# A decoder layer with expert retrieval: nine places for expert rows and two buffers for streamed weights, where there were eight and three

**Trace summary.** The page is one execution under the profiler, slowest core; times in us unless marked ns, Lnnn a source line. Parts: engine busy times, 40 slices in busy tenths (PEclk is TensorE's granted clock), DMA queues, the critical chain, the costliest instruction groups (busy, mean ns, idle before and its releaser), DMA issues.

```text
span 1608.2 us, 12639 instructions
## 1 busy us (share of the span) xinstructions
PE 1332.6 (83%) x3672; PEld 649.3 (40%) x3672; DVE 1093.8 (68%) x2439; ACT 662.8 (41%) x1692; POOL 609.2 (38%) x529
## 2 busy tenths in 40 slices
PE   8998998988767799887777898897767888788775
PEld 3445455444333345443333444443333333333332
DVE  0226888777877767766767777776777766677754
ACT  0342333394333567532433585543433433333322
POOL 0002433444344344434344334443444434344431
PEclk9999999999888999999899899999898999999999
DMA  8456999999999999999999999999999999999994
GB/s 278 176 171 242 410 409 400 383 420 414 408 413 415 415 421 412 419 416 409 398 415 412 401 410 364 395 415 412 408 416 416 400 418 417 417 422 420 421 410 205
DMA packets 128309, 620.11 MB, mean 386 GB/s; under 512 B 11872, under 2 KB 45680, under 8 KB 62576
## 3 DMA queue, kind: packets, MB, share of 16 engines
q0 software_dynamic: 73728, 536.90, 81.2%
q1 hardware_dynamic: 54512, 82.41, 14.5%
HBM read 617.17 MB, written 2.10 MB: 385 GB/s over the span
## 4 chain that ended last, share of the span: by engine, by line
PE 41%; DMA 38%; ACT 10%; DVE 6%; issue 3%; POOL 2%; SPq 0%; POOLq 0%; DVEq 0%; ACTq 0%
DMA ring<-in_experts_dram,idx 38%; PE bank L809 22%; PE bank L778 3%; DVE ring L1275 3%; PE bank L585 3%; PE bank L614 3%; PE bank L616 2%; ACT L1032 2%; PE bank L582 2%; ACT small L1036 2%; POOL ring L560 2%; ACT diag L1042 1%; PE bank L752 1%; ACT L927 1%; PE bank L661 1%
## 5 line engine op out<-in xcount | busy, mean ns | idle before, releaser
L809 PE MATMUL bank<-ring,diag 128*128 128x512 f32 x1732 | 864.6, 644 | 248.5 <-ACT diag L1042 240.1
L560 POOL DMA_INDIRECT ring<-in_experts_dram,idx x512 | 606.3, 1184 | 968.8 <-PE bank L809 688.4
L809 PEld LDWEIGHTS bank<-ring,diag 128*128 128x128 f32 x1732 | 338.3, 204 | 693.8 <-issue 344.1
L1275 DVE CUSTOM_DVE_ANT_0 ring<-ring,linear_sb 128x1024 f32<-128x1024 f32 x256 | 311.5, 1223 | 201.6 <-DMA ring<-in_experts_dram,idx 201.0
L1275 DVE CUSTOM_DVE_ANT_0 ring<-ring,x_first 128x1024 f32<-128x1024 f32 x256 | 310.1, 1222 | 144.9 <-DMA ring<-in_experts_dram,idx 144.2
L1032 ACT ACTIVATE small<-small 128x2 f32<-128x2 f32 x256 | 51.8, 202 | 611.7 <-DVE small L1275 610.6
L1042 ACT ACTIVATE diag<-ident,small 128x128 f32<-128x128 f32 x433 | 154.5, 395 | 8.4
L1036 ACT ACTIVATE small<-small 128x1 f32<-128x1 f32 x512 | 122.8, 287 | 8.4
L778 PE MATMUL bank<-wst,x1T 128*128 128x256 f32 x512 | 117.8, 384 | 0.0
L778 PEld LDWEIGHTS bank<-wst,x1T 128*128 128x128 f32 x512 | 98.2, 193 | 26.7 <-issue 14.2
L1288 DVE SCALAR_TENSOR_TENSOR acc<-ring,small,acc 128x1024 f32<-128x1024 f32 x79 | 100.9, 1277 | 7.5 <-ACT small L1036 4.2
(11 more groups left out here) (172 smaller groups left out, 1042.0 us busy)
## 6 DMA issues: line engine op xcount, KB each, us to landing
wst<-in_w_query_dram SPq DMA_DIRECT2D x32, 1024.0 KB, 25.0
wst<-in_w_out_dram SPq DMA_DIRECT2D x16, 1024.0 KB, 11.3
ring<-in_w_in_dram SPq DMA_DIRECT2D x4, 2048.0 KB, 10.4
wst<-in_w_in_dram SPq DMA_DIRECT2D x8, 1024.0 KB, 14.9
ring<-in_experts_dram,idx POOLq DMA_INDIRECT x512, 12.8
ring<-in_xT_dram SPq DMA_DIRECT2D x4, 512.0 KB, 7.0
wst<-in_w_in_dram SPq DMA_DIRECT2D x4, 512.0 KB, 7.8
wst<-in_w_in_dram SPq DMA_DIRECT2D x1, 2048.0 KB, 9.1
```

The lines of the kernel that those rows point to most:

```text
L560: g.indirect_dma_start(rows[s], None, experts, bass.IndirectOffsetOnAxis(ap=idx[:, col:col + 1], axis=0)).then_inc(landed[s], 16)
L809: mm = t.matmul(bank[n][:], diag[:, s, :], rows[s][:, D + n * 512:D + (n + 1) * 512], start=VALS[m] == (VALS[b * SLOTS - 1] if b else 0) + ...
L1275: ins = v.tensor_tensor_reduce(u, u, x_sb[b % 2], 1.0, 0.0, ALU.mult, ALU.add, dots[:, s:s + 1])
```

**Starting point.**

| | us |
|---|---|
| time before, median of 3 runs | 1611.06 (1607.73 to 1612.12) |
| profiled execution, its time | 1610.13 |
| its span in the trace | 1608.2 |
| TensorE matmul busy | 1332.6 |
| VectorE busy | 1093.8 |
| ScalarE busy | 662.8 |
| GpSimd busy | 609.2 |
| VectorE waiting for gathered rows | 345.2 |
| TensorE matmuls waiting for the diagonal matrices | 240.1 |

**Computes.**

```python
mix = hybrid_mixer(x, ...)                     # x @ w_in, gated linear attention and stick-breaking attention, @ w_out
x = layer_norm(ALPHA * x + mix, ln1_g, ln1_b)

# peer_ffn
qry = (xt @ w_query).reshape(T, 8, 2, 128)
scores = jnp.einsum('thpc,hpnc->thpn', qry, sub_keys)
...                                            # top 16 of each half, top 16 of their 256 sums, per head
idx, gate = ...                                # 8 heads x 16 = 128 experts per token
def block(args):                               # 128 tokens
    xb, ib, gb = args
    u = expert_u[ib]
    h = jax.nn.gelu(jnp.einsum('tkd,td->tk', u, xb), approximate=False)
    vsel = expert_v[ib]
    return jnp.einsum('tk,tkd->td', gb * h, vsel)

x = layer_norm(ALPHA * x + ffn, ln2_g, ln2_b)
```

**Change tried.** The ring gets nine places and the weight stream two buffers. The small columns and the diagonal matrices that were addressed by the place in the ring are addressed otherwise: the marks (dots, activations, weights) by the tick modulo five, the diagonals by the place in the ring of nine. The weights of the gate projection lie in the ninth place during the opening, so the first gather into it waits until they have been used. The first two weight pieces are loaded after the `ks` projection.

```diff
-RING = 8
+RING = 9
+MARKS = 5
-WST = 3
+WST = 2
...
-        wa = wst[:, 4096:4096 + KC * RANK].rearrange("p (k n) -> p k n", k=KC)
-        wg = wst[0:RANK, 4096 + KC * RANK:4096 + KC * RANK + 2 * P]
+        wa = ring[:, 16384:16384 + KC * RANK].rearrange("p (k n) -> p k n", k=KC)
+        wg = ring[0:RANK, 16384 + KC * RANK:16384 + KC * RANK + 2 * P]
-        piece = [wst[:, i * PIECE:(i + 1) * PIECE] for i in (2, 0, 1)]
+        piece = [wst[:, i * PIECE:(i + 1) * PIECE] for i in range(WST)]
...
-        dots = small[:, 440:448]
-        acts = small[:, 448:456]
-        wts = small[:, 456:464]
+        dots = small[:, 440:440 + MARKS * GROUP]
+        acts = small[:, 450:450 + MARKS * GROUP]
+        wts = small[:, 460:460 + MARKS * GROUP]
...
-            sp_eng.wait_ge(u_ready, 2)
-            load_piece(0)
             sp_eng.wait_ge(proj_done, TILE_AT["qs", 0] + 1)
             load_w("vs")
             sp_eng.wait_ge(proj_done, TILE_AT["ks", 0] + 1)
+            load_piece(0)
             load_piece(1)
-            load_piece(2)
...
                 if i % TOPK == 0:
                     pool.wait_ge(routed, n // TOPK + 1)
+                if n == 8:
+                    pool.wait_ge(u_ready, 2)
...
-                    s = i % RING
+                    s, t = (b * SLOTS + i) % RING, t0 + i - i0
                     if not is_added(b, i):
-                        a.activation(diag[:, s, :], ident[:], ACT.Copy, scale=wts[:, s:s + 1]).then_inc(diag_done, 1)
+                        a.activation(diag[:, s, :], ident[:], ACT.Copy, scale=wts[:, t:t + 1]).then_inc(diag_done, 1)
```

More of the change, by code:

```diff
@@ L369, in hybrid_layer @@
         kgT = x1T[:].rearrange("p (h b) t -> p h (b t)", h=2)
-        kstT = diag[:].rearrange("p (b h) n -> p b h n", b=NB)
+        kstT = diag[:, 0:2 * NB, :].rearrange("p (b h) n -> p b h n", b=NB)
         aT = ogT[0:RANK, 2, :, :].rearrange("p k n -> p (k n)")
@@ L1027, in weigh @@
                 b, i0 = g // TICKS, g % TICKS * GROUP
-                s0 = i0 % RING
+                t0 = g % MARKS * GROUP
                 act.wait_ge(dot_done, g + 1)
@@ L1031, in weigh @@
                     act.wait_ge(su_ready, 7)
-                st(a.activation(acts[:, s0:s0 + GROUP], dots[:, s0:s0 + GROUP], ACT.Gelu))
+                st(a.activation(acts[:, t0:t0 + GROUP], dots[:, t0:t0 + GROUP], ACT.Gelu))
                 st.wait()
                 for i in range(i0, i0 + GROUP):
-                    s, col = i % RING, (b % 2) * SLOTS + i
-                    ins = a.activation(wts[:, s:s + 1], acts[:, s:s + 1], ACT.Copy, scale=gates[:, col:col + 1])
+                    t, col = t0 + i - i0, (b % 2) * SLOTS + i
+                    ins = a.activation(wts[:, t:t + 1], acts[:, t:t + 1], ACT.Copy, scale=gates[:, col:col + 1])
                 ins.then_inc(wt_done, 1)
@@ L1271, in dot @@
                 for m in range(b * SLOTS + i0, b * SLOTS + i0 + GROUP):
-                    s = m % RING
+                    s, t = m % RING, g % MARKS * GROUP + m % GROUP
                     dve.wait_ge(landed[s], 16 * (m // RING + 1))
                     u = rows[s][:, 0:D]
-                    ins = v.tensor_tensor_reduce(u, u, x_sb[b % 2], 1.0, 0.0, ALU.mult, ALU.add, dots[:, s:s + 1])
+                    ins = v.tensor_tensor_reduce(u, u, x_sb[b % 2], 1.0, 0.0, ALU.mult, ALU.add, dots[:, t:t + 1])
                 ins.then_inc(dot_done, 1)
@@ L1287, in add @@
                             dve.wait_ge(add_done, ADDS[m] - 1)
-                        v.scalar_tensor_tensor(out=acc[:], in0=rows[s][:, D:2 * D], scalar=wts[:, s:s + 1], in1=acc[:],
+                        v.scalar_tensor_tensor(out=acc[:], in0=rows[s][:, D:2 * D], scalar=wts[:, t:t + 1], in1=acc[:],
                                                op0=ALU.mult, op1=ALU.add).then_inc(add_done, 1)
```

**Predicted.** Transfers bound the kernel where the change acts, with TensorE also full in the attention stretch. About 25 us of waits, about half hidden, gave plus 14, minus 3 for the extra gather: about 11 us more, 1622 us, range 1594 to 1650.

**Effect.** The kernel now needs 3.2% more time.

With the change the kernel takes 1662.66 us (median of 4 runs, 1661.41 to 1663.95) against 1610.03 us of the kernel before in the same comparison (1607.73 to 1612.12). The ratio is 1.0324, with a 95% interval of 1.0308 to 1.034.

What follows compares the result with a forecast made beforehand.

Steps and rivals of the forecast that it cites:

- Direction, and what bounds the kernel: Whole kernel: transfers bound it where the change acts; about 11 us more, slower by over 0.3% given chance 0.56.
- The forecast of 3 us for the ninth place: Expert-row ring: a sixth gather deepens a full queue and moves no byte less; 3 us gained where the share dips.
- A DMA share of 1.01 to 1.02: From about 160 us to the end: transfers at their limit, some 410 GB/s, in the attention stretch and later.
- Two single waits: Projection weights: second half of qs makes TensorE stand 7 to 13 us; the query piece at 257.91 another 5 to 10.
- the gathers in flight hide half: Stretch with no TensorE room: five gathers in flight (about 13 us) hide about half of 25 us waits, leaving 14.
- the size of the waits: Stretch where TensorE has no room: its waits for late weight pieces sum to about 25 us.
- 10 us to all the others: Later pieces of the pass and output weights in three token blocks: short leads, 10 us more where TensorE lacks room.

**Why the prediction was wrong.**

**Main cause.** The third weight buffer was what let a piece of weights be requested early enough. With two buffers a piece is requested when the piece two before it is done, and TensorE then stands: 69.5 us of waits for streamed weights, none of them in the kernel before. With the buffer taken away and the ring left at eight places the kernel took 1672.7 us against 1611.35: 61 us more. The ninth place gave a part back: 6 us with three buffers (1614.27 to 1608.2 us, in a pair that scores with one head's keys), and some 9 us with two (61 us lost without it, 53 with it). The change also loads the first two weight pieces later in the opening. No run put that back alone, but the two kernels are level up to the second pass of the input projection, which begins at 158.65 us before and at 157.86 us after.

**Direction, and what bounds the kernel: right.** The forecast was 1622 us, slower, because the transfers are at their limit and a ninth place moves no byte less, while late weights stop TensorE. The kernel was slower for that reason. The forecast of 3 us for the ninth place was half of the 6 us measured. A DMA share of 1.01 to 1.02 from 160 us to the end was a little too high a reading of the kernel before: it was 0.97 from 280 to 320 us and 0.98 from 900 to 1000 us.

**Two single waits: right.** In the second pass of the input projection, the weights of one projection (`qs`) come in two halves. The second half is requested only when the first is done; forecast were 7 to 13 us, measured was one wait of 12.9 us. A query piece requested 4.9 us ahead of its use was forecast to cost 5 to 10 us and cost 8.8.

**The step that failed most: "the gathers in flight hide half".** The prediction took TensorE's waits in this pass at 25 us, let the gathers already in flight cover half of them, and came to 14 us (half of 25 is 12.5). In the pass, from its first matmul to the next query after its last, the kernel before took 153.47 us and the changed one 197.82, for the same work (stretch, busy us of PE, PEld, DVE, ACT and POOL, granted clock, DMA share, GB/s):

```profile
158.65:312.12 153.47, 147.51 (x464) 76.90 (x463) 125.76 (x256) 52.16 (x141) 62.42 (x48) 0.99 1.01 400
```

```profile
157.86:355.68 197.82, 155.11 (x463) 80.33 (x462) 128.18 (x265) 54.48 (x145) 63.96 (x48) 0.90 0.81 320
```

The first is the kernel before, the second the one after. TensorE's idle time went from 6.0 to 42.7 us (stretch less busy time), 36.7 us more, which matches its waits for streamed weights there: 7.7 + 12.9 + 8.8 + 4.6 + 2.1 = 36.1 us. Its busy time went from 147.51 to 155.11 us for as many matmuls, as the mean granted clock fell from 0.99 to 0.90. Together 44.4 us: of the waits nothing was hidden, and the slower clock came on top.

The first wait shows how. TensorE stood from 208.06 to 215.75 us, and then worked without a pause:

```profile
208.06:215.75 7.69, 0.01 (x2) 0.03 (x1) 5.74 (x13) 2.07 (x4) 0.00 (x1) 0.76 1.02 413
215.75:222.94 7.19, 7.19 (x22) 5.27 (x23) 0.00 (x0) 1.89 (x4) 0.00 (x0) 0.79 0.11 27
```

During the wait the DMA goes on at a share of 1.02, as the prediction said. But no place of the ring comes free in that time, so GpSimd cannot issue the next gather until 222.94 us:

```profile
222.94 0.94 POOL L561 DMA_INDIRECT ring<-in_experts_dram,idx  x1 [14.88 <-PE bank L810]
```

When TensorE resumes, the rows have landed and the DMA runs dry: 27 GB/s for 7.19 us. An engine that was busy 96% of the time before has no room to make up for the wait.

After the pass, where TensorE has room, it was otherwise. Four more waits of 33.5 us together lengthened the rest of the span by only 8.7 us (1296.1 to 1304.8 us), the gain of the ninth place included. So where the engine has room, most of the waits did not lengthen the kernel. That both limits meet in the attention stretch, where the pass lies, was in the prediction; that half is hidden there does not follow from it.

**The other failed step: the size of the waits.** The prediction summed 25 us; measured were 36.1 us in the pass and 33.5 us behind it. Beyond the two waits that it had right, it gave 10 us to all the others.

It took 14.9 us, the landing time of a projection piece, for query pieces too. On the page of the kernel before, a query piece takes longer:

```profile
wst<-in_w_query_dram SPq DMA_DIRECT2D x32, 1024.0 KB, 25.0
```

So a query piece that is requested 18 us ahead, which the prediction passed over, comes late too: it was requested at 189.23 us and used at 215.75, after a wait of 7.7 us. The 25 us is a median: two query pieces later in the pass, where the mean DMA share was 0.81, landed in 13.5 and 15.7 us. Whether the idle DMA is the reason is not shown.

Query pieces behind the pass had no term. They make the 33.5 us: one, requested behind two output pieces, kept TensorE waiting for 16.1 us at 1141 us, and the stretch from 1000 to 1300 us moved 4.5 MB less, worth 11 us.

How much the slow landing costs was measured. A query piece comes in runs of 1 KB of DRAM. With query pieces laid out in runs of 8 KB, landing in 9.5 us, the changed kernel took 1625.23 us, and the kernel before with the same layout 1598.27. So what the change costs falls from 53 to 27 us: the slow landing is about half of the loss. In the kernel before, the landing times were 25.0, 14.9 and 11.3 us for pieces in runs of 1, 2 and 4 KB, and 9.1 us for the query pieces once they had runs of 8 KB, beside gathers in runs of 8 KB.
**The sum as measured.** 36.7 us of idle time and 7.6 us of slower work in the pass, and 8.7 us behind it, less 0.8 us by which the pass began earlier, are the 52 us between the two spans (1608.2 and 1660.5 us).

**What to carry to other kernels.**

- A buffer taken from a stream moves every request one use later. List the uses in order with the time between them and set each gap against the landing time of that very stream, under load: here 25.6 us for one stream and 14.3 us for another of the same size.
- Transfers in flight cover a wait only if the engine behind them can catch up afterwards. Where engine and transfers were both full, 36.1 us of waits cost 44.4 us; where the engine had room, 33.5 us of waits cost 8.7.
- The layout in DRAM is a cheap remedy for a late stream: runs of 8 KB in place of 1 KB took 37 us from the changed kernel and 14 us from the kernel before.

**What the hardware showed that was not expected.**

- The length of the runs sets how a stream fares beside another: 1 MB of query weights landed in 25.6 us in runs of 1 KB and in 9.5 us in runs of 8 KB, with the same gathers beside it.
- At a DMA share of 1.01 there was still something to gain from one more gather in flight: 6 us, 1614.27 to 1608.2, with three buffers. In which stretch is not shown.
- A wait costs TensorE more than its length. After it had stood for 7.68 us, the 16 matmul records of a query took 5.20 us, where those at the same place took 3.65 us in the kernel before; over the whole pass TensorE's busy time grew by 7.6 us. The granted clock was 0.50, which is 1.2 GHz, from 215.7 to 218 us, right behind the wait, and 1.00, 2.4 GHz, from 222 to 226 us. The Trainium skill (TensorE: Matmul & The Clock Gate, section What's actually happening) says that the clock gate lowers TensorE's clock to half when it has been idle; the trace agrees, with that 0.50 behind the wait.
